# First two feature groups of v summed together, x tile by x tile, in six PSUM banks

### Which function is being tuned?

```python
h = rms_norm(x, g)                        # x: (2048, 1024)
z = gelu(h @ w_in + b_in)                 # w_in: (1024, 4096)
u, v = split(z, 2, axis=-1)               # 2048 features each
v = rms_norm(v, v_norm_g)                 # 4 groups of 512 features
v = einsum('gts,bcsgd->bctgd', tril(w_s), v) + b_s
x = x + (u * v) @ w_out
x = x + conv_ffn(rms_norm(x, g2))
out = rms_norm(x, g3)
```

### Which lines change?

The first two groups of v are summed together. Panels 0 to 7 now hold one x tile each, with the 512 features of group 0 and then those of group 1, and the six sums fill six banks; groups 2 and 3 follow as before, with other banks. The x tiles are loaded one per panel, the first two panels by halves, and only the gains of the parameters are loaded at the start. The sums of the squares move from GpSimd to VectorE, in four steps, and the norm is worked out after the sixth and seventh panel. The v bias is loaded with panel 8 and not with panel 4. A second set of v tiles takes the place of other scratch space, and drains, bias additions and low parts get new places in the order of the panels.

```diff
     RAW, SPLIT = 4, 4
+    HALVED = 2
+    WARM_UP = 11
+    SUM_AFTER = 5
...
-        v_tile = scratch[:, 0:CH * COLS].rearrange("p (c n) -> p c n", c=CH)
+        v_tiles = scratch[:, 0:2 * CH * COLS].rearrange("p (i c n) -> p i c n", i=2, c=CH)
+        V_HOME = (0, 1, 1, 0)
...
-        V_BANKS = ((0, 1, 2), (3, 4, 5))
-        U_BANKS = (0, 1, 2, 7)
-        MIX_BANKS = (3, 4, 5, 6)
+        V_BANKS = ((0, 1, 2), (3, 4, 5), (6, 7, 0), (1, 2, 3))
+        U_BANKS = (4, 5, 6, 7)
+        MIX_BANKS = (0, 1, 2, 3)
...
+        DRAIN_BEFORE = {7: (0, 1), 8: (2, 3), 9: (4, 5), 12: (8,), 16: (11,)}
+        DRAIN_AFTER = {11: (6, 7), 15: (9, 10)}
+        BIAS = {7: (0, 1, 2), 8: (3, 4, 5), 11: (6, 7, 8), 15: (9, 10, 11)}
+        V_LO = {8: (0, 1), 9: (2, 3), 10: (4, 5), 12: (6, 7), 13: (8,), 16: (9, 10), 17: (11,)}
+        H_STEPS = {8: (0,), 9: (1,), 10: (2, 3), 11: (4,), 12: (5,), 13: (6,), 14: (7,)}
...
-            def load_x(n):
-                k0, k1 = X_PIECES[n]
-                sp.dma_start(x[:, k0:k1, :], x_t[:, k0:k1, :]).then_inc(x_loaded[n], 16)
-            load_x(0)
-            sp.dma_start(w_raw[:, 0, 0:COLS], weights[0, :, 0:COLS]).then_inc(first_loaded, 16)
-            load_x(1)
-            sp.dma_start(w_raw[:, 0, COLS:PANEL], weights[0, :, COLS:PANEL]).then_inc(w_loaded[0], 16)
-            for p in range(1, PANELS):
+            def load_x(k):
+                sp.dma_start(x[:, k, :], x_t[:, k, :]).then_inc(x_loaded[k], 16)
+            for p in range(PANELS):
+                if p < KT:
+                    load_x(p)
+                if p < HALVED:
+                    sp.dma_start(w_raw[:, p, 0:COLS], weights[p, :, 0:COLS]).then_inc(first_loaded[p], 16)
+                    sp.dma_start(w_raw[:, p, COLS:PANEL], weights[p, :, COLS:PANEL]).then_inc(w_loaded[p], 16)
+                    continue
                 if p >= RAW:
                     sp.wait_ge(w_ready, p - RAW + 1)
-                if p + 1 < len(X_PIECES):
-                    load_x(p + 1)
                 sp.dma_start(w_raw[:, p % RAW, :], weights[p]).then_inc(w_loaded[p % RAW], 16)
-                if p == RAW:
+                if p == RAW - 1:
+                    sp.dma_start(par[:, 2 * KT:], params[:, 2 * KT:]).then_inc(par_loaded, 16)
+                if p == 2 * RAW:
                     sp.dma_start(b_v[:, :], v_bias.partition_broadcast(P)).then_inc(b_v_loaded, 16)
-                if p == 2 * RAW:
+                if p == 2 * RAW + 1:
                     sp.dma_start(ws[:, :, :], gate_w).then_inc(ws_loaded, 16)
-                if p == 2 * RAW + 1:
+                if p == 2 * RAW + 2:
...
-            act.dma_start(par[:, :], params).then_inc(par_loaded, 16)
+            def x_hi(k):
...
+            for k in range(SPLIT):
+                x_hi(k)
+                if k < HALVED:
+                    act.wait_ge(first_loaded[k], 16)
+                    nc.scalar.activation(w_hi[:, k, 0:COLS], w_raw[:, k, 0:COLS], ACT.Copy).then_inc(first_hi_ready, 1)
+                    act.wait_ge(w_loaded[k], 16)
+                    nc.scalar.activation(w_hi[:, k, COLS:PANEL], w_raw[:, k, COLS:PANEL],
                                          ACT.Copy).then_inc(w_hi_ready, 1)
                 else:
-                    split(n - 1)
-                q = n - 1
-                nc.scalar.activation(x_sq[:, 2 * q:2 * q + 2, :], x[:, 2 * q:2 * q + 2, :],
-                                     ACT.Square).then_inc(x_squared, 1)
+                    split(k)
+                square_x(k)
...
-                f = (p + 1) // Q - 1
-                if 0 <= f < GROUPS and (p + 1) % Q == 1:
-                    v_drain(f, 2)
+                if SPLIT <= p + SPLIT < KT:
+                    x_hi(p + SPLIT)
+                    square_x(p + SPLIT)
+                for n in DRAIN_BEFORE.get(p, ()):
+                    v_drain(*divmod(n, CH))
                 if p + SPLIT < PANELS:
                     split(p + SPLIT)
+                for n in DRAIN_AFTER.get(p, ()):
+                    v_drain(*divmod(n, CH))
...
+            def add_squares(q):
+                dve.wait_ge(x_squared, 2 * q + 2)
+                if q > 1:
+                    dve.wait_ge(x_summed, q - 1)
+                nc.vector.tensor_tensor(x_sq[:, 0:2, :], x_sq[:, 0:2, :], x_sq[:, 2 * q:2 * q + 2, :],
+                                        ALU.add).then_inc(x_summed, 1)
+            def x_lo(k):
+                dve.wait_ge(xg_hi_ready, k + 1)
+                nc.vector.scalar_tensor_tensor(out=xg[:, 1, k, :], in0=x[:, k, :], scalar=g_mix[:, k:k + 1],
+                                               in1=xg[:, 0, k, :].bitcast(f32), op0=ALU.mult,
+                                               op1=ALU.subtract).then_inc(xg_ready, 1)
...
+            for k in range(SPLIT):
+                x_lo(k)
+                if k < HALVED:
+                    for half, hi, ready in ((0, first_hi_ready, first_ready), (1, w_hi_ready, w_ready)):
+                        dve.wait_ge(hi, k + 1)
+                        cols = slice(half * COLS, (half + 1) * COLS)
+                        nc.vector.tensor_tensor(w_lo[:, k, cols], w_raw[:, k, cols], w_hi[:, k, cols].bitcast(f32),
+                                                ALU.subtract).then_inc(ready, 1)
                 else:
-                    split(n - 1)
+                    split(k)
...
+                if p in (0, 2, 3):
+                    add_squares((0, 2, 3).index(p) + 1)
+                if p == SPLIT - 1:
+                    dve.wait_ge(x_summed, Q - 1)
+                    nc.vector.tensor_tensor(x_sq[:, 0, :], x_sq[:, 0, :], x_sq[:, 1, :], ALU.add).then_inc(x_summed, 1)
+                for n in V_LO.get(p, ()):
+                    v_lo(*divmod(n, CH))
...
-            for q in range(1, Q):
-                pool.wait_ge(x_squared, q + 1)
-                if q > 1:
-                    pool.wait_ge(x_summed, q - 1)
-                nc.gpsimd.tensor_tensor(x_sq[:, 0:2, :], x_sq[:, 0:2, :], x_sq[:, 2 * q:2 * q + 2, :],
-                                        ALU.add).then_inc(x_summed, 1)
-            pool.wait_ge(x_summed, Q - 1)
-            nc.gpsimd.tensor_tensor(x_sq[:, 0, :], x_sq[:, 0, :], x_sq[:, 1, :], ALU.add).then_inc(x_summed, 1)
...
-            for _ in range(10):
+            for _ in range(WARM_UP):
                 nc.tensor.matmul(ps[:, NORM_BANKS[0], 0:P], ones[:, :], ones[:, :], start=True, stop=True)
-            for f in range(GROUPS):
+            def v_step(p, f, k, t):
+                for c in range(CH):
+                    if k == 0 and f == 2:
+                        pe.wait_ge(*((mean_ready, 1), (r_wide_ready, 1), (v_biased, 1))[c])
+                    if k == 0 and f == 3:
+                        pe.wait_ge(v_biased, c + 2)
+                    mm = product(ps[:, v_bank(f, c), :], parts(xg, k, slice(c * P, (c + 1) * P)),
+                                 weight_cols(p, t), k == 0, k == KT - 1)
+                    if k == KT - 1 and not (f and c == CH - 1):
+                        mm.then_inc(v_summed, 1)
+                return mm
+            operands = [parts(xg, 0, slice(c * P, (c + 1) * P)) for c in range(CH)]
+            pe.wait_ge(xg_hi_ready, 1)
+            pe.wait_ge(first_hi_ready, 1)
+            for c in range(CH):
+                nc.tensor.matmul(ps[:, v_bank(0, c), :], operands[c][0], weight_cols(0, 0)[0], start=True, stop=False)
+            pe.wait_ge(xg_ready, 1)
+            for c in range(CH):
+                nc.tensor.matmul(ps[:, v_bank(0, c), :], operands[c][1], weight_cols(0, 0)[0], start=False, stop=False)
+            pe.wait_ge(first_ready, 1)
+            for c in range(CH):
+                nc.tensor.matmul(ps[:, v_bank(0, c), :], operands[c][0], weight_cols(0, 0)[1], start=False, stop=False)
+            for k in range(KT):
+                for f in range(2):
+                    if k == 0 and f == 0:
+                        continue
+                    if k < HALVED and f == 0:
+                        pe.wait_ge(first_ready, k + 1)
+                    else:
+                        pe.wait_ge(w_ready, k + 1)
+                    pe.wait_ge(xg_ready, k + 1)
+                    mm = v_step(k, f, k, f)
+                mm.then_inc(w_used, 1)
+                if k == SUM_AFTER:
+                    pe.wait_ge(x_summed, Q)
+                    sum_squares(SUM_BANKS[0], x_sq[:, 0, :], range(0, CH * P, P))
+                if k == SUM_AFTER + 1:
+                    pe.wait_ge(diag_ready, CH)
+                    spread_norm(NORM_BANKS[0])
+            for f in range(2, GROUPS):
                 for q in range(Q):
                     p = V0 + Q * f + q
                     for t in range(2):
-                        k = 2 * q + t
-                        if p == 0 and t == 0:
-                            pe.wait_ge(first_ready, 1)
-                        else:
-                            pe.wait_ge(w_ready, p + 1)
-                        if f == 0:
```

(104 more changed lines are left out.)

### What did one profiled run look like?

How to read it: one execution, slowest core, us unless ns; L and a number is a source line. 1 busy time by engine, 2 the same in 40 slices (tenths; PEclk the granted TensorE clock), 3 DMA queues, 4 the chain that set the end, 5 groups by cost and what they waited for, 6 DMA issues and landing times.

```text
span 381.2 us, 6365 instructions; the slowest of 8 cores (378.3 to 381.2 us)
## 1 busy us (share of the span) xinstructions
PE 369.2 (97%) x2524; PEld 342.5 (90%) x2524; DVE 266.5 (70%) x398; ACT 214.3 (56%) x343; POOL 44.7 (12%) x56
## 2 busy tenths in 40 slices
PE   6889999999999999999999999999999999999994
PEld 5668888899999999999999999999999998888882
DVE  2794658556867697556599999998888888445421
ACT  3946394766644535445467667766665665334312
POOL 0332002001221240101242100000000000000001
PEclk9899999999999999999999999999999999999999
DMA  6979625343646433654454355775554554455302
GB/s 169 326 238 234 211 77 166 110 136 141 206 159 198 159 111 121 213 184 175 168 192 166 132 200 176 217 208 177 187 199 167 181 197 175 169 202 179 115 0 110
DMA packets 18606, 65.29 MB, mean 171 GB/s; under 512 B 2064, under 2 KB 2448, under 8 KB 18448
## 3 DMA queue, kind: packets, MB, share of 16 engines
q1 hardware_dynamic: 18432, 64.77, 50.8%
q10 hardware_dynamic: 144, 0.12, 0.1%
HBM read 63.82 MB, written 1.05 MB: 170 GB/s over the span
## 4 chain that ended last, share of the span: by engine, by line
PE 91%; DVE 3%; DMA 3%; issue 1%; SPq 1%; ACT 0%; POOLq 0%; POOL 0%
PE ps L715 87%; DMA w_raw<-weights 3%; PE ps L764 2%; DVE operand_a L519 2%; DVE w_lo L431 1%; PE ps L765 1%; PE ps L864 0%; SPq L253 0%; PE ps L739 0%; ACT w_hi L290 0%; PE ps L745 0%; DVE scratch L653 0%; POOLq L66 0%; POOL r_out L660 0%; DVE mixed L477 0%
## 5 line engine op out<-in xcount | busy, mean ns | idle before, releaser
L431 DVE TENSOR_TENSOR w_lo<-w_raw,w_hi 128x1024 fp32r<-128x1024 f32 x113 | 141.7, 1258 | 69.2 <-ACT w_hi L290 68.8
L290 ACT ACTIVATE w_hi<-w_raw 128x1024 fp32r<-128x1024 f32 x113 | 119.0, 1056 | 109.5 <-PE ps L715 100.2
L715 PE MATMUL ps<-operand_a,w_hi 128*128 128x258 f32 x768 | 138.5, 282 | 0.0
L715 PEld LDWEIGHTS ps<-operand_a,w_hi 128*128 128x128 f32 x768 | 119.1, 189 | 0.0
L715 PE MATMUL ps<-operand_a,w_lo 128*128 128x258 f32 x384 | 108.8, 283 | 0.0
L715 PE MATMUL ps<-operand_b,w_hi 128*128 128x258 f32 x448 | 82.2, 285 | 0.0
L715 PEld LDWEIGHTS ps<-operand_a,w_lo 128*128 128x128 f32 x384 | 72.5, 189 | 0.0
L715 PEld LDWEIGHTS ps<-operand_b,w_hi 128*128 128x128 f32 x448 | 69.3, 189 | 0.1
L715 PE MATMUL ps<-w_hi,operand_a 128*128 128x512 f32 x192 | 63.0, 404 | 4.8 <-DVE w_lo L525 3.2
L715 PE MATMUL ps<-operand_b,w_lo 128*128 128x258 f32 x224 | 63.2, 282 | 0.0
L715 PE MATMUL ps<-w_hi,operand_c 128*128 128x512 f32 x176 | 55.7, 395 | 0.0
(11 more groups left out here) (82 smaller groups left out, 298.3 us busy)
## 6 DMA issues: line engine op xcount, KB each, us to landing
w_raw<-weights SPq DMA_DIRECT2D x113, 512.0 KB, 3.4
x<-x_t SPq DMA_DIRECT2D x3, 384.0 KB, 10.0
row<-v_bias SPq DMA_DIRECT2D x1, 1024.0 KB, 11.8
out<-scratch SPq DMA_DIRECT2D x4, 256.0 KB, 2.3
b_s<-gate_bias SPq DMA_DIRECT2D x1, 520.0 KB, 10.3
w_raw<-weights SPq DMA_DIRECT2D x2, 256.0 KB, 5.4
row<-out_gain SPq DMA_DIRECT2D x1, 512.0 KB, 6.9
x<-x_t SPq DMA_DIRECT2D x2, 192.0 KB, 4.4
```

Source lines behind the costliest of these rows:

```text
L290: nc.scalar.activation(w_hi[:, p % SPLIT, :], w_raw[:, p % RAW, :], ACT.Copy).then_inc(w_hi_ready, 1)
L431: nc.vector.tensor_tensor(w_lo[:, p % SPLIT, :], w_raw[:, p % RAW, :], w_hi[:, p % SPLIT, :].bitcast(f32), ALU.subtract).then_inc(w_ready, 1)
L715: mm = nc.tensor.matmul(out_ap, left[l], right[r], start=first and n == 0, stop=last and n == 2)
```

### How fast was the old version?

| what | before |
|---|---|
| median of 3 runs | 382.39 us (382.27 to 382.67) |
| the profiled execution's own time, its span | 382.96 us, 381.2 us |
| TensorE, VectorE, ScalarE, GpSimd busy | 97%, 70%, 56%, 12% |
| granted TensorE clock, 10 to 15 us; each other 5 us up to 75 | 0.66; 1.00 |
| DMA, second of 40 slices (9.5 to 19 us) | 326 GB/s |
| x tile, panel, v bias, parameters | 192, 512, 1024, 112.5 KB |
| ScalarE drain of one 128x512 tile of v | 617 + 632 + 187 + 616 ns |
| split of a panel by ScalarE, by VectorE (mean) | 1056 ns, 1258 ns |

### What happened to the run time?

Faster: a run takes 0.91% less time than it did.

The changed kernel takes 379.0 us (median of 378.73, 378.99 and 379.38) against 382.53 us for the kernel before: a ratio of 0.9909, with a 95% interval of 0.9896 to 0.9922, so 3.5 us less (3.0 to 4.0). In some executions of these kernels a group of cores stands at a lower granted clock; such executions (here one of 401.99 us) are left out of medians and ratios, and where a kernel had no other, only its cores at full clock are read. The profiled execution took 378.73 us, with a span of 377.0 us on its slowest core, against 382.96 and 381.2 us before. Both profiled executions lie at the edge of their runs, so their 4.2 us are more than the medians give; the mean span of their eight cores falls by 3.7 us, from 379.9 to 376.2.

What follows compares the result with a forecast made beforehand. The prediction took the kernel to be bound by TensorE, starved only at the start; panel 2 starting 4.7 us earlier, with later work fitting under TensorE, led to 378.0 us, between 376.4 and 380.2 us.

Steps and rivals of the forecast that it cites:

- The pace of TensorE: Once fed, TensorE runs 174 matmuls in 40.24 us without a wait, 0.231 us each; their number stays the same.
- the place of the gain, the start: At the start TensorE is starved of data; only there can the change move the end, by 4.7 us at panel 2.
- the first nine: TensorE's first nine matmuls need no low parts to begin and end near 7.7 us.
- the second half of panel 0: It takes x tile 1's place in the load queue (landed at 7.71 us before) and lands at 8.0 us.
- the second nine: TensorE's next nine matmuls start at 9.4 us, after a split of 0.63 us and 0.78 us until usable.
- The gain of 4.7 us at panel 2: TensorE starts panel 2, with 36 matmuls done, at 15.7 to 15.8 us against 20.53 us before.
- the clock would hold: At the start, TensorE's idle time is shorter than 2.31 us, so the granted clock was expected not to fall.
- The price of such a fall: If the granted clock falls again at the start, 1.7 us of the gain are given back.
- later, squares on VectorE and the banks of v fit under TensorE: After the start, VectorE's sums of squares and the banks of v were to fit under TensorE's work.
- the feared double drains at panels 7 to 9: ScalarE's double drains delay splits, TensorE waits 4 us; with the clock fallen too, 383.4 us; slower had chance 0.03.

### Why was the prediction right, and where it was not?

The main cause of the 3.5 us, as far as the runs divide them, is that less data stands ahead of TensorE's work at the start: an x tile now feeds eighteen matmuls and not nine, and it is loaded beside the one panel that needs it. With the x tiles loaded ahead of the panels as before, and nothing else changed, 1.6 of the 3.5 us were given back (ratio 0.9952 against 0.9909). TensorE reached panel 2 at 15.87 us instead of 20.53 on the slowest cores of the profiled executions, and at 15.3 instead of 19.0 on the mean of their eight cores. What stays gained with that old order, 1.8 us by the ratio, lies in the rest of the change, with the first mixing's loss already taken off; how they divide between the summation by x tile, VectorE freed of GpSimd's additions, the halved panel 1 and the early first matmuls was not tried.

- The pace of TensorE, 0.231 us a matmul, and the place of the gain, the start, were right. The forecast steps were the first nine over near 7.7 us (7.46), the second half of panel 0 landed at 8.0 (8.10), the second nine at 9.4 (9.51), and panel 2 at 15.7 to 15.8 (15.87). The gain of 4.7 us at panel 2 was reckoned from a core whose clock had fallen, and is that of the slowest cores alone; the mean of the eight cores gains 3.6 us there.
- That the clock would hold, as the idle time is shorter than 2.31 us, came true on all eight cores of the changed kernel's profiled execution: 1.00 (2.4 GHz) from 5 to 75 us. In part this was luck. In a kernel with the same start, which only shortens v's last drains, one core of eight fell to 0.66 over 10 to 15 us after a wait of 2.26 us. The price of such a fall, forecast at 1.7 us, was about 1.5 us there. In the kernel before it cost nothing that the time shows: five idle matmuls put in to keep the clock up held it at 1.00 on the slowest core, and the time stayed at a ratio of 0.9999 (0.9989 to 1.0009), for the matmuls were over sooner and the wait for panel 1's data was 1.33 us in place of 0.46. A slow stretch that ends ahead of a wait for data costs nothing; with no wait behind it, it costs what it is longer.
- That VectorE held the start up was not in the sum. While GpSimd added squares, two low parts of x tiles took VectorE 2.63 us, and 1.15 us with GpSimd idle. With the squares on VectorE and the old order of loads the kernel took 0.65 us less (ratio 0.9983, 0.9966 to 1.0001), and 0.95 us less on the mean of its cores; in its profiled execution the slowest core lost 1.7 us to a clock that fell to 0.66 behind a wait of 2.09 us. In the new order it is worth nothing that could be seen: with the squares back on GpSimd cores 4 to 7 took 376.4 us on the mean of two executions, against 376.5 us.
- The step that failed is "later, squares on VectorE and the banks of v fit under TensorE". The squares do, and the feared double drains at panels 7 to 9 held nothing up; TensorE waits for no panel there. But v's last drains, on which the norm of v and the gate weights hang, had no slack before: the last scaled gate weights were done 0.05 us ahead of the matmul that reads them. Now they begin later: VectorE adds the bias of the last group 1.65 us behind the start of u, and 0.2 us before, for it is busy with the operands of u. TensorE waits 0.8 us at the first mixing (v by the gate weights), and its lead falls from 5.1 to 4.0 us, on the mean of the cores from 4.4 to 3.7. With the last drains shortened by about 0.45 us each (square sums over one column), the wait was gone and the first two mixings lay 3.58 us apart instead of 4.83.

So on the slowest cores a start worth 4.7 us was forecast well, 0.4 us more came from a wait ahead of panel 3 that went too (5.1 us at the start of u), and 1.1 us were given back 70 us later. The prediction allowed 0.3 us for all that (378.0 us, 4.4 less); measured were 379.0 and 3.5 less, of which the profiled executions, at the edge of their runs, show 4.2, and the mean of their cores 3.7. That VectorE's order of work causes the late bias additions is read from the trace; a new order was not tried.

### What carries over to other kernels?

While a kernel starts, count the bytes that must land before each stretch of matmuls, and order loads and sums so that each byte feeds the most work. A stretch that runs slowly and ends in a wait for something else is free: once the waits are taken away, the same fall of the clock costs time. The time of the slowest core can hide most of a gain, so read the mean of the cores beside it. After making an early stage faster, look for the next chain that had no slack: it moves only if the engines ahead of it are free sooner too.

### What did the runs show of the hardware?

A VectorE instruction of two SBUF inputs all but stops while GpSimd adds from SBUF: the low part of one x tile took 2.21 us beside a GpSimd sum of 2.48 us, and 0.61 us just ahead of it. The Trainium skill, page "SBUF — State Buffer", section "Who interferes with whom", says that such an instruction contends with a GpSimd instruction that reads SBUF, and that "issue order, not op shape, decides who blocks"; the trace agrees, since the low part began after the sum and ended 0.42 us after its end (16.73 + 2.21 = 18.94, and 16.04 + 2.48 = 18.52). VectorE's own sum of the same 128x768 took 0.95 us.

The clock fell to a mean of 0.66 over 10 to 15 us after waits of 0.94 and 2.31 us on a core of the kernel before, and stayed at 1.00 on the changed kernel's slowest core after one wait of 2.05 us. With the same start it fell to 0.66 after one wait of 2.26 us, on one core of a kernel with shorter last drains, and panel 2 came about 1.5 us later.
